# Trunk layer on 8 cores: rope's second product and the final weight's product from GpSimd to VectorE, 16 low parts too, all orders planned anew

**Profiler page.** How to read it: one execution, slowest core, us unless ns; L and a number is a source line. 1 busy time by engine, 2 the same in 40 slices (tenths; PEclk the granted TensorE clock), 3 DMA queues, 4 the chain that set the end, 5 groups by cost and what they waited for, 6 DMA issues and landing times.

```text
span 198.3 us, 2938 instructions; the slowest of 8 cores (189.0 to 198.3 us)
## 1 busy us (share of the span) xinstructions
PE 176.3 (89%) x1044; PEld 148.2 (75%) x1044; DVE 140.1 (71%) x230; ACT 101.5 (51%) x165; POOL 78.0 (39%) x52
## 2 busy tenths in 40 slices
PE   0599999999999999999999999996679999995940
PEld 0377787679989989989989999774466878874720
DVE  0684922984797998999999989999993410546171
ACT  5597704426357456954278706642434448670051
POOL 4008317934402301899100720999554001055021
PEclk9999889999888999988899999997978999997596
DMA  5999990937849200996307657690501643300002
GB/s 106 288 304 312 343 298 9 245 140 204 267 133 296 83 3 0 293 323 231 107 0 193 235 212 210 221 285 7 172 3 13 240 131 109 107 0 0 0 0 55
DMA packets 10415, 30.63 MB, mean 154 GB/s; under 512 B 1440, under 2 KB 1568, under 8 KB 10400
## 3 DMA queue, kind: packets, MB, share of 16 engines
q1 hardware_dynamic: 10192, 30.04, 49.3%
q10 hardware_dynamic: 208, 0.40, 0.7%
HBM read 29.90 MB, written 0.26 MB: 152 GB/s over the span
## 4 chain that ended last, share of the span: by engine, by line
PE 70%; DVE 17%; issue 4%; DMA 2%; POOL 2%; ACT 2%; SPq 0%; POOLq 0%; DVEq 0%; ACTq 0%
PE psum L1203 15%; PE psum L1206 14%; PE psum L1209 14%; PE psum L1373 6%; PE psum L1267 6%; PE psum L1281 5%; DVE w_lo L514 3%; DMA w_raw<-w_first 2%; PE psum L1411 2%; PE psum L1199 2%; DVE k_raw L1121 2%; PE psum L1258 2%; PE psum L1336 2%; DVE k_lo L1127 1%; DVE bias L1054 1%
## 5 line engine op out<-in xcount | busy, mean ns | idle before, releaser
L514 POOL TENSOR_TENSOR w_lo<-w_raw,w_hi 128x1024 fp32r<-128x1024 f32 (+1 forms) x22 | 56.2, 2573 | 55.2 <-ACT w_hi L683 55.2
L683 ACT ACTIVATE w_hi<-w_raw 128x1024 fp32r<-128x1024 f32 (+2 forms) x43 | 42.4, 1002 | 18.1 <-PE psum L1281 9.5
L1203 PE MATMUL psum<-hT_hi,w_hi 128*128 128x264 f32 (+1 forms) x136 | 41.7, 307 | 0.3 <-DVE f L931 0.3
L1209 PE MATMUL psum<-hT_hi,w_lo 128*128 128x264 f32 (+1 forms) x136 | 41.1, 302 | 0.0
L1206 PE MATMUL psum<-hT_lo,w_hi 128*128 128x264 f32 (+1 forms) x136 | 40.9, 301 | 0.0
L514 DVE TENSOR_TENSOR w_lo<-w_raw,w_hi 128x1024 fp32r<-128x1024 f32 (+1 forms) x21 | 31.7, 1535 | 8.6 <-ACT w_hi L683 8.5
L1203 PEld LDWEIGHTS psum<-hT_hi,w_hi 128*128 128x128 f32 (+1 forms) x136 | 27.2, 200 | 1.8 <-DVE f L931 0.6
L1206 PEld LDWEIGHTS psum<-hT_lo,w_hi 128*128 128x128 f32 (+1 forms) x136 | 27.2, 200 | 1.0
L1209 PEld LDWEIGHTS psum<-hT_hi,w_lo 128*128 128x128 f32 (+1 forms) x136 | 27.1, 199 | 0.8
L1373 PE MATMUL psum<-aT,xk 128*128 128x256 f32 (+2 forms) x80 | 22.9, 428 | 0.0
L1203 PE MATMUL psum<-w_hi,hT_hi 128*128 128x512 f32 (+1 forms) x32 | 14.8, 463 | 7.2 <-ACT w_hi L683 7.2
(11 more groups left out here) (193 smaller groups left out, 293.4 us busy)
## 6 DMA issues: line engine op xcount, KB each, us to landing
w_raw<-w_chunks SPq DMA_DIRECT2D x42, 512.0 KB, 5.5
xk<-tokens_k SPq DMA_DIRECT2D x8, 320.0 KB, 5.4
xT<-tokens_t SPq DMA_DIRECT2D x8, 264.0 KB, 7.5
w_raw<-w_first SPq DMA_DIRECT2D x4, 256.0 KB, 6.3
w_raw<-w_ik SPq DMA_DIRECT2D x1, 288.0 KB, 11.7
consts<-t_consts SPq DMA_DIRECT2D x1, 278.5 KB, 11.7
kcos<-t_kcos SPq DMA_DIRECT2D x1, 264.0 KB, 15.0
ksin<-t_ksin SPq DMA_DIRECT2D x1, 264.0 KB, 14.9
```

The lines of the kernel that those rows point to most:

```text
L514: return eng.tensor_tensor(low_part(c), raw(c), high_part(c).bitcast(F32), ALU.subtract)
L683: act.activation(high_part(c), raw(c), ACT.Copy).then_inc(whi.sem, 1)
L1203: pe.matmul(dst, a_hi, m_hi, start=first, stop=False)
L1209: return pe.matmul(dst, a_lo, m_hi, start=False, stop=last)
```

**Old kernel.**

| what | value |
| --- | --- |
| time, median of 2 runs | 200.14 us (200.0 to 200.28) |
| the profiled execution's own time | 200.15 us |
| its span, slowest core (core 6) | 198.3 us |
| spans of the 8 cores | 189.0 to 198.3 us |
| mean granted clock of TensorE by core | 0.910 to 0.939 |
| PE busy | 176.3 us (89%) |
| DVE busy | 140.1 us (71%) |
| ACT busy | 101.5 us (51%) |
| POOL busy | 78.0 us (39%) |
| low parts: on POOL, on DVE | 22 (56.2 us), 21 (31.7 us) |

**Task.**

```python
h = concat([meta, x])
proj = rms_norm(h, mix_norm) @ w_in
aq, ak, av, ag, iq, ik, iw, hq, hf, hi, hg = split_columns(proj)
# group A: an indexer scores the keys, each query keeps 128 real keys and sees the 16 meta tokens
o_attn = rms_norm(sparse_attention(aq, ak, av, iq, ik, iw, ...), attn_norm_g) * silu(ag)
# group B: gated linear recurrence with forget gate f(hf)
o_hgrn = rms_norm(hgrn2(hq, hf, hi, lower_bound), hgrn_norm_g) * silu(hg)
h = h + concat([o_attn, o_hgrn]) @ w_out
return rms_norm(h, final_norm)[:, N_META:]
```

**Patch.** POOL no longer multiplies the swapped keys by ksin (step krope) nor the first half of y by the final weight (step final). DVE does both, the second as a new step ygain. Of the 43 low parts POOL keeps 6 (hq 1 to 3, aq 0, aq 1, ag 0), where it had 22; DVE takes 37. The order of all five lists is new, that of the chunk loads too. In PE's list o0 0-1 and o1 0-1 stood ahead of mixAT; now all of o0 and o1 stand behind it. The core of the diff (the lists of ACT and SP and the first part of PE's are left out):

```diff
-aT 1, piece 5, piece 6, hg 2-7, G 0, G 1, hi 0, G 2, score 3, hi 1, G 3, score 2, hi 2, G 4, hi 3, G 5, score 1
-hi 4-5, qT hg, G 6, score 0, G 7, probT 0, hi 6, probT 1, hi 7, pv 0, pv 1, probT 2, probT 3, ag 0-1, pv 2, pv 3
-probT_own, mixHT, ag 2-3, pv_own, ag 4-7, o1 0-1, asum, qT ag, o0 0-1, mixAT, o0 2-3, o1 2, o0 4-7, o1 3-7
...
+ak 1 0 4-7, G 0, ak 0 0 0-6, score 2, ak 0 0 7, ak 0 1 0-7, G 1, hi 0, G 2, hi 1, G 3, hi 2, G 4, hi 3, score 3, G 5
+hi 4, score 1, G 6, score 0, hi 5-6, G 7, probT 0, probT 1, hi 7, pv 0, probT 2, probT 3, pv 1, hg 0-7, pv 2, pv 3
+qT hg, probT_own, ag 0-2, pv_own, ag 3-7, mixHT, asum, qT ag, mixAT, o0 0-3, o1 0, o0 4-7, o1 1-7
...
 DVE_PLAN = """
-hT 0, lo av 0, sq 1, hT 1, lo av 1, hT 2, sq 2, lo av 2, lo av 3, hT 3, sq 3, hT 4, sq 4, hT 5, sq 5, hT 6, sq 6, hT 7
-sq 7, floor, ms, floor2, lo iq 1, lo hf 1, ikmul, lo iq 0, lo hf 2, ikvar, lo iq 3, mulf 0 1, own av, iktwo, mulf 1 0
-mulf 0 0, lo hq 0, lo hq 3, rope iq, gate 0, mulf 3 1, qT iq, mulf 1 1, kiT, lo hq 2, gate 1, index 0, index 1
-index 2, index 3, mulf 3 0, mulf 2 0, summed, gate 3, lo ak 0, lo ak 1, find 0, qT hq, mulf 2 1, take 0, find 1
-take 1, find 2, take 2, find 3, take 3, find 4, take 4, find 5, take 5, find 6, take 6, find 7, take 7, find 8, gate 2
-lo aq 3, lo hg 0, take 8, sums, piece 0, decays, rope aq, qinf, lo hg 1, gated 0, find 9, take 9, qT aq, piece 1
-find 10, take 10, find 11, take 11, gated 1, find 12, gated 2, piece 2, gated 3, take 12, gated 4, piece 3, gated 5
-find 13, take 13, piece 4, find 14, take 14, piece 5, find 15, piece 6, take 15, krope 3, krope 2, ksplit 3, biases
-ksplit 2, lo ag 0, lo o0 0, score 3, krope 1, score 2, ksplit 1, krope 0, score 1, ksplit 0, qT hg, score 0, hnorm
-lo o1 0, mix 1, mixlow 1, attn, lo o1 3, asum, qT ag, mix 0, mixlow 0, final 0, yrest, final 1, final 2, scaled
+hT 0, lo av 0, hT 1, sq 1, lo av 1, hT 2, sq 2, lo av 2, lo av 3, hT 3, sq 3, hT 4, sq 4, lo av 4, lo av 5, sq 5, hT 5
+hT 6, sq 6, hT 7, sq 7, lo hf 0, lo ikw 0, ms, lo hf 1, lo hf 2, lo hf 3, floor, mulf 0 0, floor2, own av, lo iq 2
+lo iq 0, ikmul, lo iq 1, lo iq 3, ikvar, lo hq 0, mulf 3 1, iktwo, rope iq, lo ak 1, kiT, mulf 0 1, mulf 2 0, qT iq
+gate 0, index 0, index 1, mulf 1 0, index 2, index 3, mulf 2 1, summed, gate 2, lo ak 2, lo ak 0, mulf 1 1, find 0
+take 0, find 1, take 1, find 2, take 2, find 3, lo ak 3, gate 1, qT hq, mulf 3 0, take 3, find 4, take 4, gate 3
+lo aq 2, lo aq 3, find 5, sums, take 5, decays, rope aq, qinf, piece 0, gated 0, find 6, gated 1, piece 1, gated 2
+qT aq, gated 3, piece 2, gated 4, piece 3, gated 5, take 6, piece 4, find 7, piece 5, take 7, piece 6, find 8, take 8
+krope 2, find 9, take 9, ksplit 2, krope 3, find 10, take 10, ksplit 3, find 11, take 11, find 12, take 12, find 13
+take 13, find 14, take 14, find 15, take 15, biases, krope 1, score 2, krope 0, ksplit 1, score 3, ksplit 0, lo hg 1
+score 1, lo hg 2, lo hg 0, score 0, lo hg 3, lo ag 2, lo ag 1, lo ag 3, hnorm, lo o0 2, lo o0 1, lo o1 1, lo o0 0
+qT hg, lo o0 3, attn, lo o1 0, mix 1, asum, mixlow 1, qT ag, mix 0, mixlow 0, lo o1 2, lo o1 3, final 0, ygain, yrest, final 1
+final 2, scaled
 """
 POOL_PLAN = """
-floor, lo av 4, lo av 5, ownT, norm, lo ikw 0, lo hf 0, lo hf 3, rotations, lo iq 2, ikrs, lo hq 1, kzero, lo ak 2
-lo ak 3, lo aq 0, lo aq 1, lo aq 2, lo hg 2, lo hg 3, krope 3, krope 2, lo ag 2, krope 1, krope 0, lo ag 1, lo ag 3
-lo o0 1, lo o0 3, lo o1 2, hnorm, lo o0 2, asum, lo o1 1, final 0, scaled
+floor, ownT, norm, rotations, ikrs, lo hq 1, lo hq 2, kzero, lo hq 3, lo aq 0, lo aq 1, lo ag 0, hnorm, asum, scaled
 """
...
@@ -418,7 +417,7 @@
         kd = signal("s_kd", keys(ON_DVE, "gate"))
         accs = signal("s_acc", keys(ON_DVE, "index"))
         exped = signal("s_exp", keys(ON_ACT, "score"))
-        k_sin, k_roped = signal("s_ksin", keys(ON_POOL, "krope")), signal("s_kroped", keys(ON_DVE, "krope"))
+        k_roped = signal("s_kroped", keys(ON_DVE, "krope"))
         k_high, k_done = signal("s_khigh", keys(ON_ACT, "ksplit")), signal("s_kdone", keys(ON_DVE, "ksplit"))
         gated = signal("s_gated", keys(ON_DVE, "gated"))
         s_lbexp, s_lb, s_floor, s_summed = sem("s_lbexp"), sem("s_lb"), sem("s_floor"), sem("s_summed")
@@ -625,21 +624,12 @@
 
                     pool.wait_ge(s_summed, 1)
                     pool.memset(k_swap[:], 0.0).then_inc(s_kzero, 1)
-                elif kind == "krope":
-                    j = step[1]
-                    pool.wait_ge(s_swap[j // 2], 64)
-                    pool.wait_ge(s_rot, 2)
-                    pool.tensor_tensor(k_swap[:, j, :], k_swap[:, j, :], ksin[:], ALU.mult).then_inc(k_sin.sem, 1)
                 elif kind == "hnorm":
                     pool.wait_ge(s_osq, 1)
                     rstd(rs_h, ms_h, 1.0 / GK, s_ors, OWN)
                 elif kind == "asum":
                     pool.wait_ge(s_asum, 1)
                     pool.tensor_tensor(rs_a, rs_a, mhalf[:, 0:1], ALU.pow).then_inc(s_ars, 1)
-                elif kind == "final":
-                    pool.wait_ge(s_yadd, 1)
-                    pool.wait_ge(s_fb, 16)
-                    pool.tensor_tensor(fb[:, 0:512], y[:, 0:512], fb[:, 0:512], ALU.mult).then_inc(s_ygain, 1)
                 elif kind == "scaled":
                     pool.wait_ge(s_yms, 1)
                     pool.tensor_tensor(rs_y, rs_y, mhalf[0:OWN, 0:1], ALU.pow).then_inc(s_yrs, 1)
@@ -1118,8 +1108,8 @@
                     j = step[1]
                     dve.wait_ge(s_rot, 2)
                     dve.wait_ge(s_swap[j // 2], 64)
-                    link(dve.tensor_tensor(k_raw[:, j, :], k_raw[:, j, :], kcos[:], ALU.mult))
-                    k_sin.wait(dve, j)
+                    dve.tensor_tensor(k_raw[:, j, :], k_raw[:, j, :], kcos[:], ALU.mult)
+                    link(dve.tensor_tensor(k_swap[:, j, :], k_swap[:, j, :], ksin[:], ALU.mult))
                     dve.tensor_tensor(k_raw[:, j, :], k_raw[:, j, :], k_swap[:, j, :], ALU.add).then_inc(k_roped.sem, 1)
                 elif kind == "ksplit":
                     j = step[1]
@@ -1151,6 +1141,10 @@
                     dve.tensor_scalar(rs_a, bank(mi, step)[:, 0:1], 1.0 / AW, EPS, ALU.mult, ALU.add).then_inc(s_asum, 1)
                     dve.wait_ge(s_ars, 1)
                     dve.tensor_scalar(fold_rs[:], fold[:, 0:OWN], rs_a, None, ALU.mult).then_inc(s_foldrs, 1)
+                elif kind == "ygain":
+                    dve.wait_ge(s_yadd, 1)
+                    dve.wait_ge(s_fb, 16)
+                    dve.tensor_tensor(fb[:, 0:512], y[:, 0:512], fb[:, 0:512], ALU.mult).then_inc(s_ygain, 1)
                 elif kind == "yrest":
 
                     lows.wait(dve, 1)
```

More of the change, by code:

```diff
@@ L118 @@
-hi 4-5, qT hg, G 6, score 0, G 7, probT 0, hi 6, probT 1, hi 7, pv 0, pv 1, probT 2, probT 3, ag 0-1, pv 2, pv 3
-probT_own, mixHT, ag 2-3, pv_own, ag 4-7, o1 0-1, asum, qT ag, o0 0-1, mixAT, o0 2-3, o1 2, o0 4-7, o1 3-7
+av 0 0, av 2 0, av 1 0, av 0 1, av 2 1, av 1 1, av 0 2, av 1 2, av 2 2, av 0 3, av 1 3, av 3 0-2, av 0 4, av 1 4
+av 3 3-4, av 0 5-6, av 1 5, av 0 7, ms, av 3 5, hf 0 0 0-1, av 2 3-4, av 4 0-6, hf 0 0 2-3, R 1, hf 0 0 4, R 0
+hf 0 0 5-7, av 4 7, av 2 5-7, av 1 6, av 3 6, ikw 0-7, iq 0-1, ikT, av 3 7, av 1 7, iq 2-6, hf 3 1 0-7, iq 7, hf 2 0 0
@@ new lines @@
+hf 2 1 0, hf 2 0 1, hf 0 1 0, hf 2 0 2, hf 0 1 1-6, hf 2 0 3, hf 0 1 7, kiT, hf 2 0 4-5, qT iq, hf 2 0 6-7, hf 2 1 1-2
+hf 1 0 0-2, index 0, index 1, hf 1 0 3-6, index 2, hf 1 0 7, hf 2 1 3, index 3, hf 2 1 4-7, hq 0-5, hf 1 1 0-7
+hf 3 0 0-4, ak 1 1 0, ak 3 1 0-5, hq 6-7, ak 1 1 1, hf 3 0 5-6, qT hq, aq 0-1, ak 3 1 6-7, hf 3 0 7, ak 1 1 2-7
+ak 2 1 0-4, aq 2-3, ak 1 0 0-1, ak 3 0 0-3, ak 2 1 5-6, aq 4-5, ak 2 1 7, piece 0, aq 6-7, ak 2 0 0-7, ak 1 0 2
+ak 3 0 4-6, qT aq, piece 1, aT 0, piece 2, piece 3, ak 3 0 7, aT 2, piece 4, piece 5, aT 3, piece 6, ak 1 0 3, aT 1
@@ L120 @@
+ak 1 0 4-7, G 0, ak 0 0 0-6, score 2, ak 0 0 7, ak 0 1 0-7, G 1, hi 0, G 2, hi 1, G 3, hi 2, G 4, hi 3, score 3, G 5
+hi 4, score 1, G 6, score 0, hi 5-6, G 7, probT 0, probT 1, hi 7, pv 0, probT 2, probT 3, pv 1, hg 0-7, pv 2, pv 3
+qT hg, probT_own, ag 0-2, pv_own, ag 3-7, mixHT, asum, qT ag, mixAT, o0 0-3, o1 0, o0 4-7, o1 1-7
 """
 ACT_PLAN = """
-sq 0, hT 0, high av 0, sq 1, hT 1, high av 1, hT 2, sq 2, high av 2, high av 3, hT 3, sq 3, hT 4, sq 4, high av 4
-hT 7, high av 5, sq 5, hT 5, sq 6, hT 6, high ikw 0, sq 7, high hf 0, out av 0, floor, out av 1, high iq 1, high hf 3
@@ L124 @@
[L124 to L132, removed]
+sq 0, hT 0, high av 0, hT 1, sq 1, high av 1, hT 2, sq 2, high av 2, high av 3, hT 3, sq 3, hT 4, sq 4, high av 4
@@ new lines @@
+high av 5, sq 5, hT 5, sq 6, hT 6, hT 7, sq 7, high hf 0, high ikw 0, out av 0, high hf 1, high hf 2, high hf 3, R 1
+R 0, floor, out av 4, out av 2, high iq 2, high iq 0, high iq 1, high iq 3, ikT, high hq 0, out av 1, out av 3
```

(19 more changed lines are left out.)

**Estimate beforehand.** Bounds: a full DVE that PE waits for in the middle, and at the end a chain of small steps, then clock 0.80, both worsened by POOL. 200.1 - 2.0 (middle) - 2.5 (tail) = 195.6 us, range 191.5 to 200.5.

**Outcome.** Change in run time: -4.6%.

| | before | after |
| --- | --- | --- |
| time, median | 199.9 us (10 runs) | 191.63 us (11 runs) |
| ratio to before | | 0.9544, 95% interval 0.9508 to 0.9581 |
| the profiled execution's own time | 200.15 us | 189.74 us |
| its slowest core | 198.3 us | 187.9 us |
| mean of its 8 cores' spans | 194.6 us | 186.8 us |

What follows compares the result with a forecast made beforehand.

Steps and rivals of the forecast that it cites:

- DVE's sum: DVE's total work: 23 us added, about level after 8.6 us from large low parts, about 6 from rope, perhaps as much again elsewhere.
- The count of low parts: Work moved from POOL to DVE: 16 more low parts at 1.23 us each, 19.7 us.
- The tail chain: Small steps PE waits for at the end: fold's scaling and the wait before it, together about 1.0 us instead of 4.1.
- The eight output matmuls: Matmuls that ran ahead of mixAT now run behind it, costing some 1.9 us at PE's speed before the stall.
- the two terms of the sum: Gains subtracted from 200.1 us: 2.0 us in the middle of the kernel and 2.5 us net at its end.
- The middle: Where DVE is full and PE loses 4.7 us waiting for its products; 2.0 us of that counted as gained.
- the tail: The kernel's end, where PE waits for a chain of small steps, then runs at clock 0.80; net gain 2.5 us.
- should leave the clock higher: At the kernel's end, a shorter wait of PE was expected to raise its granted clock; no size given.
- the pair: Fold's scaling, 2.33 us, and its wait, 1.75 us, near the kernel's end: about 1.0 us instead of 4.1.
- The way to the other side: DVE's slow operations get no faster, the full middle takes more work, PE starves: 206 us; slower by over 2%, chance 0.10.

**Why the prediction came out too small.**

**What was forecast.** 195.6 us, 4.5 us less than before; measured 191.63 us, a ratio of 0.9544 (0.9508 to 0.9581), so 9.1 us off 199.9 (8.3 us between the medians). The direction was right, the size about half.

**The main cause** is that POOL's products kept DVE's products standing still. A DVE product waited until POOL's running products had ended: one that takes 1.2 us took 7.82 us, and ended 1.1 us after the last of the POOL products that ran beside it. Some of DVE's scalings waited in the same way (2.33 us for one that takes 0.25). Taking 19 of POOL's 22 low parts and its rope and final products away, and giving it three others, freed DVE, and so PE, which waits for DVE. With the old orders of all engines and only POOL's work moved (19 low parts and the rope and final products, placed where they hold nothing up), the kernel took 201.78 us beside 202.08 us for the full change and 208.18 us for the kernel before, on one chip. With the new orders and the work back on POOL it was slower than before, a ratio of 1.054. With 7 products added on POOL that nobody waits for, rope's operations took 2.3 to 2.4 us again, and the mean of the eight cores was idle for 4.0 us more and lost 2.4 us more near half clock than in the changed kernel; the ratio was 0.989 (0.972 to 1.005), on a chip where the changed kernel was not timed. With 11 fills, which read nothing, it was as fast as without (201.78 against 202.08 us).

**DVE's sum was right.** The prediction added 23 us of work to DVE and expected contention to give about as much back. DVE was busy for 140.1 us before and 143.0 us after; a large low part went from 1.74 to 1.22 us, rope's addition from 1.47 to 0.71 us. So 20 us came back for the 23 added. The mechanism was named, but as a slowing; where the traces show both engines, it was a full stop until a POOL instruction ended. The count of low parts was right only in the balance: 19 moved to DVE and three moved the other way.

**The tail chain was right.** A scaling of 2.33 us behind a wait of 1.75 us was to become about 1.0 us in all; it became 0.67 us of wait and 0.25 us. The eight output matmuls moved behind mixAT as expected.

**The step that failed is the size of the two terms of the sum, and what both lacked is the clock.** The middle was put at 2.0 of the 4.7 us for which PE stood still there, and the tail at 2.5 us net. The prediction said that a shorter wait "should leave the clock higher", for the tail alone, and put no number to it: 3.1 us off the pair less 1.9 us of matmuls moved behind is 1.2 us, so 1.3 us of its 2.5 have no row behind them. On the core that set the time, in slices of 1 us, the runs showed instead:

| part of the span | idle, before and after | lost near half clock | lost at about 0.81 |
| --- | --- | --- | --- |
| up to 110 us | 7.5, 11.1 us | 0, 0 us | 9.0, 6.2 us |
| 110 to 172 us | 4.8, 1.0 us | 3.2, 0 us | 0.2, 0.2 us |
| from 172 us | 9.4, 6.8 us | 3.2, 1.5 us | 0, 0.2 us |

The middle gave 3.8 us of idle time and 3.2 us of half clock, about 7 us (6.5 us by the windows) where 2.0 stood in the sum; the tail gave 4.3 us by this count (4.7 us by the windows) where 2.5 stood. Over the eight cores the mean gained 4.2 us of idle time, close to the 4.5 us of the forecast, and 3.1 us of half clock on top. The trace of the kernel before had it. Behind the wait ahead of mixAT the matmuls of 512 columns start 0.43 us apart until 187 us, where the one at 178.56 us is followed after 0.23 us:

```profile
178.56 0.39 PE L1267 MATMUL psum<-w_hi,mixT 128*128 128x512 f32 x1
178.79 0.40 PE L1281 MATMUL psum<-w_lo,mixT 128*128 128x512 f32 x1
181.25 1.97 PE L1430 MATMUL psum<-fold_rs,attn 128*128 128x64 f32 x8 [2.06 <-DVE fold_rs L1153]
...
183.97 0.63 PE L1267 MATMUL psum<-w_hi,mixT 128*128 128x512 f32 x1
184.40 0.63 PE L1281 MATMUL psum<-w_lo,mixT 128*128 128x512 f32 x1
```

Chance had a part in the size: five of the eight cores had the same wait and did not fall to half clock behind it, and the slowest core sets the time. Its 2.8 us fewer at 0.81 were luck of its die, too; the mean of the eight cores lost as much there as before.

**The way to the other side**, that DVE's operations would not get shorter, that PE would starve and the time be 206 us, did not come. When the work went back to POOL under the new orders, the kernel took 209.5 us, but there DVE did not have the added work.

**What stayed open**: how much the new orders are worth on a chip with a higher clock. At 0.84 they were worth nothing that could be measured. With the old orders on cores at a clock of 0.99, PE was idle for 17.9 us and never near half clock, no worse than the mean core of the changed kernel, which speaks against a large gain from the new orders.

**What to carry to other kernels.**

When two-input elementwise work is shared between GpSimd and VectorE, compare each VectorE operation's mean with its shortest in the timeline; where the mean is longer, look for a GpSimd product that ends just before it does, and count moved work at its time alone. Price a wait of TensorE by its length and by the slow matmuls behind it, both read from the timeline, and look at all cores: the slow matmuls came on three of eight, and the slowest core counts. And when an experiment undoes half of a change, read its new waits before its time: here a few misplaced low parts hid the whole gain (a ratio of 1.004 with them, and 0.973 on another chip once five low parts had been moved).

**What the runs showed of the hardware.**

- A VectorE product of 1.2 us began during the second of five GpSimd products that ran in a row with 0.1 us or less between them, and ended, 7.82 us later, only after the fifth: it did not get in between two of them. Under seven linked products, 2.33 us from one to the next, one VectorE operation got in at the end of each, also with less than 0.1 us between them. What made the difference stays open.
- GpSimd fills of 128x1024, 0.95 us each, left VectorE's two-input operations at 0.70 us. A TENSOR_SCALAR of 64x512 took 0.94 us under them and 0.42 us while GpSimd rested. The Trainium skill (SBUF — State Buffer, Who interferes with whom) says that a two-input operation contends with a GpSimd instruction "that reads SBUF", not with one that only writes it; for the two-input operations the traces agree.
- MAX8 and MATCH_REPLACE8 kept their 682 and 668 ns in both kernels, whatever POOL did; each has one large input.
- Waits of TensorE of 2.0 to 2.1 us were followed by a granted clock of 0.5 on three of eight cores, waits of 0.2 us in a stretch of small matmuls also on three, and waits of 3.4 us on all eight.
- The same kernel took 191.6 us on one chip and 202.1 us on another, with mean granted clocks of 0.94 to 0.96 and of 0.84. The change's ratio moved with it, from 0.954 to 0.975.
